# The second layer's gate without a Silu table: exponential, logarithm, exponential on ScalarE, with two weight splits moved

**Trace summary.** How to read it: one execution, slowest core, us unless ns; L and a number is a source line. 1 busy time by engine, 2 the same in 40 slices (tenths; PEclk the granted TensorE clock), 3 DMA queues, 4 the chain that set the end, 5 groups by cost and what they waited for, 6 DMA issues and landing times.

```text
span 371.4 us, 6159 instructions; the slowest of 8 cores (369.0 to 371.4 us)
## 1 busy us (share of the span) xinstructions
PE 351.1 (95%) x2042; PEld 289.3 (78%) x2042; DVE 263.8 (71%) x472; ACT 201.7 (54%) x318; POOL 39.3 (11%) x29
## 2 busy tenths in 40 slices
PE   6799999799989999999999999999999999999894
PEld 5488798687878888888888888898787865588672
DVE  2499499778595787759596776977468737599633
ACT  3694848535635452663546265465285338486922
POOL 2100400005001300500050041220000010000000
PEclk9999999999998999999999999999999999999999
DMA  6995182311210410311050123122305999950001
GB/s 167 293 326 191 57 240 72 115 49 56 67 58 11 159 33 26 109 62 58 1 172 0 58 64 107 59 64 106 114 2 184 288 323 292 315 240 3 0 2 56
DMA packets 12014, 42.72 MB, mean 115 GB/s; under 512 B 1248, under 2 KB 1520, under 8 KB 11856
## 3 DMA queue, kind: packets, MB, share of 16 engines
q1 hardware_dynamic: 11232, 39.35, 32.8%
q0 software_dynamic: 752, 2.99, 2.9%
HBM read 41.81 MB, written 0.52 MB: 114 GB/s over the span
## 4 chain that ended last, share of the span: by engine, by line
PE 76%; DVE 8%; issue 5%; ACT 5%; DMA 3%; SPq 1%; DVEq 1%; ACTq 0%
PE ps L458 15%; PE ps L460 14%; PE ps L459 14%; PE ps L482 6%; PE ps L569 5%; PE ps L743 4%; PE ps L515 3%; DMA x_raw<-x_t 3%; PE ps L483 3%; PE ps L533 2%; PE ps L505 1%; PE ps L779 1%; PE ps L469 1%; PE ps L831 1%; DVE run L1373 1%
## 5 line engine op out<-in xcount | busy, mean ns | idle before, releaser
L458 PE MATMUL ps<-h,w_hi 128*128 128x512 f32 x224 | 90.2, 403 | 0.0
L460 PE MATMUL ps<-h,w_lo 128*128 128x512 f32 x224 | 87.6, 391 | 0.0
L459 PE MATMUL ps<-h,w_hi 128*128 128x512 f32 x224 | 87.4, 390 | 0.0
L437 POOL TENSOR_TENSOR w_lo<-raw,w_hi 128x1024 fp32r<-128x1024 f32 x13 | 32.3, 2495 | 191.5 <-ACT w_hi L915 191.5
L460 PEld LDWEIGHTS ps<-h,w_lo 128*128 128x128 f32 x224 | 42.2, 188 | 9.1
L458 PEld LDWEIGHTS ps<-h,w_hi 128*128 128x128 f32 x224 | 42.2, 188 | 8.5 <-issue 0.2
L459 PEld LDWEIGHTS ps<-h,w_hi 128*128 128x128 f32 x224 | 42.3, 189 | 8.3 <-issue 0.2
L482 PE MATMUL ps<-h,w_hi 128*128 128x384 f32 x128 | 39.8, 376 | 0.1
L915 ACT CAST w_hi<-raw 128x1024 fp32r<-128x1024 f32 x34 | 35.3, 1041 | 1.5 <-PE ps L460 1.5
L483 PE MATMUL ps<-h,w_lo 128*128 128x192 f32 x128 | 32.7, 255 | 0.0
L1248 DVE TENSOR_TENSOR w_lo<-raw,w_hi 128x1024 fp32r<-128x1024 f32 x21 | 25.6, 1220 | 2.3 <-ACT w_hi L915 2.2
(11 more groups left out here) (263 smaller groups left out, 678.7 us busy)
## 6 DMA issues: line engine op xcount, KB each, us to landing
raw<-weights SPq DMA_DIRECT2D x38, 512.0 KB, 3.4
w_q<-weights SPq DMA_DIRECT2D x4, 1024.0 KB, 11.8
x_raw<-x_t SPq DMA_DIRECT2D x7, 512.0 KB, 10.9
raw<-weights SPq DMA_DIRECT2D x1, 2048.0 KB, 12.7
w_gate_late<-weights SPq DMA_DIRECT2D x1, 2048.0 KB, 24.9
w_out<-weights SPq DMA_DIRECT2D x1, 2048.0 KB, 30.6
w_q<-weights SPq DMA_DIRECT2D x1, 2048.0 KB, 15.6
raw<-weights SPq DMA_DIRECT2D x1, 1024.0 KB, 15.2
```

What stands on the lines that cost most here:

```text
L437: pool.tensor_tensor(lo, raw[:, n % RAW_SLOTS], hi.bitcast(F32), ALU.subtract).then_inc(S.w_lo_pool, 1)
L458: pe.matmul(dst, w[0], v[0], start=start, stop=False)
L459: pe.matmul(dst, w[0], v[1], start=False, stop=False)
L460: return pe.matmul(dst, w[1], v[0], start=False, stop=stop)
```

**Starting point.**

| What | Value |
|---|---|
| median of 3 runs | 373.16 us |
| the profiled execution's own time | 372.96 us |
| its span on the slowest core | 371.4 us (all cores 369.0 to 371.4) |
| busy: TensorE matmul | 351.1 us, 95% |
| busy: VectorE | 263.8 us, 71% |
| busy: ScalarE | 201.7 us, 54% |
| granted TensorE clock, mean of a core | 0.987 to 0.996 |

**Reference program.**

```python
def swa_sink_mixer(h, w_in, sinks, w_out):
    proj = h @ w_in
    q, k, v, gate = jnp.split(proj, [D_MODEL, D_MODEL + B_KV_WIDTH, D_MODEL + 2 * B_KV_WIDTH], axis=-1)
    ...
    logits = jnp.einsum('bnqhgd,bnshd->bnhgqs', q, kb) * (B_HEAD_DIM ** -0.5)
    ...
    m = jnp.maximum(jnp.max(logits, axis=-1, keepdims=True), sink)
    e = jnp.exp(logits - m)
    p = e / (jnp.sum(e, axis=-1, keepdims=True) + jnp.exp(sink - m))
    out = jnp.einsum('bnhgqs,bnshd->bnqhgd', p.astype(vb.dtype), vb)
    out = out.reshape(bsz, seq, D_MODEL).astype(h.dtype)
    return (out * jax.nn.silu(gate)) @ w_out
```

**Change tried.** ScalarE no longer applies Silu to a half of the gate, between two table loads. It writes exp(-z), then ln(1 + that), then exp(-that), which is the sigmoid of z, each waiting for the one before; a new VectorE pass (`take_gate`) multiplies this by the projection in PSUM and by `own_rms`. The first half's three passes stand between the first and the last two quads' exponentials. The high parts of the last two weight blocks move from ahead of the last two quads' exponentials to behind the second half's three passes, still ahead of `output_high(0)`; their low parts move from ahead of `late_probs(2)` to behind `gate_output(3)`. `gate_output(0)` and `gate_output(1)` stand earlier in VectorE's order. A column `neg_rms` is added. Both table loads at the end are gone.

```diff
@@ -1143,6 +1144,7 @@
             act.wait_ge(S.halo_folded, 1)
             a.activation(halo_sq[:].rearrange("p k c -> p (k c)"), halo_ps, ACT.Square).then_inc(S.halo_squared, 1)
             act.wait_ge(S.own_rms_ready, 1)
+            a.activation(neg_rms[:], own_rms[:], ACT.Copy, scale=-1.0)
             a.activation(q_rms[:], own_rms[:], ACT.Copy, scale=DH ** -0.5).then_inc(S.q_rms_ready, 1)
             late_high_part(BLK_G + 3)
             act.wait_ge(S.h1_odd, KB // 2)
@@ -1176,10 +1178,15 @@
                 a.copy(q_dim[:, 4 * half:4 * half + 4].rearrange("p k n -> p (k n)"), ps[:, 2 + half, :])\
                     .then_inc(S.q_dim_ready, 1)
 
-            def silu_gates(g):
+            def gate_sigmoids(g):
+
+                c = slice(g * HALF, (g + 1) * HALF)
                 act.wait_ge(S.block_used, BLK_G + 4 * g + 4)
-                a.activation(gate_b[:, g * HALF:(g + 1) * HALF], ps[:, g, :], ACT.Silu, scale=own_rms[:])\
-                    .then_inc(S.gb_ready, 1)
+                a.activation(gate_b[:, c], ps[:, g, :], ACT.Exp, scale=neg_rms[:]).then_inc(S.gate_step, 1)
+                act.wait_ge(S.gate_step, 2 * g + 1)
+                a.activation(gate_b[:, c], gate_b[:, c], ACT.Ln, bias=one_col[:]).then_inc(S.gate_step, 1)
+                act.wait_ge(S.gate_step, 2 * g + 2)
+                a.activation(gate_b[:, c], gate_b[:, c], ACT.Exp, scale=-1.0).then_inc(S.gate_sig_ready, 1)
 
             def exp_logits(qd):
                 heads = range(qd * PER_QUAD, (qd + 1) * PER_QUAD)
@@ -1207,20 +1214,18 @@
             late_high_part(BLK_OUT_B + 5)
             exp_logits(0)
             exp_logits(1)
+            gate_sigmoids(0)
             probs_by_key(0)
             probs_by_key(1)
+            exp_logits(2)
+            exp_logits(3)
+            gate_sigmoids(1)
             late_high_part(BLK_OUT_B + 6)
             late_high_part(BLK_OUT_B + 7)
-            exp_logits(2)
-            exp_logits(3)
-            a.preload_act_table_set("silu_and_others")
-            silu_gates(0)
-            silu_gates(1)
             output_high(0)
             output_high(1)
             output_high(2)
             output_high(3)
-            a.preload_act_table_set("natural_log_exp_and_others")
 
 
             for half in range(2):
@@ -1651,6 +1656,13 @@
                                 row_sum[:, h].unsqueeze(2).broadcast_to([P, PER_QUAD, DH]), ALU.mult)\
                     .then_inc(S.values_scaled, 1)
 
+            def take_gate(g):
+
+                c = slice(g * HALF, (g + 1) * HALF)
+                dve.wait_ge(S.gate_sig_ready, g + 1)
+                v.scalar_tensor_tensor(gate_b[:, c], ps[:, g, :], own_rms[:], gate_b[:, c], ALU.mult, ALU.mult)\
+                    .then_inc(S.gb_ready, 1)
+
             def gate_output(qd):
                 c = slice(qd * PER_QUAD * DH, (qd + 1) * PER_QUAD * DH)
                 dve.wait_ge(S.gb_ready, qd // 2 + 1)
@@ -1675,22 +1687,24 @@
                     late_low_part(BLK_OUT_B + 5)
             sums(0)
             inverse_sums(0)
-            late_low_part(BLK_OUT_B + 6)
-            late_low_part(BLK_OUT_B + 7)
+            take_gate(0)
             late_probs(2)
             scale_values(0)
+            gate_output(0)
             sums(1)
             late_probs(3)
             inverse_sums(1)
-            gate_output(0)
             scale_values(1)
+            gate_output(1)
             scale_values(2)
-            gate_output(1)
             output_low(0)
+            take_gate(1)
+            gate_output(2)
             scale_values(3)
-            gate_output(2)
             output_low(1)
             gate_output(3)
+            late_low_part(BLK_OUT_B + 6)
+            late_low_part(BLK_OUT_B + 7)
             output_low(2)
             output_low(3)
 
```

More of the change, by code:

```diff
@@ L131, in build @@
     q_rms = sb("q_rms", [P, 1])
+    neg_rms = sb("neg_rms", [P, 1])
     neg_max = sb("neg_max", [P, QH])
@@ L275, in build @@
         halo_y_step
-        kb_ready kb_turned kb_swapped vb_scaled vb_turned vb_ready qb_ready qb_turned q_dim_ready gb_ready
+        kb_ready kb_turned kb_swapped vb_scaled vb_turned vb_ready qb_ready qb_turned q_dim_ready gate_step gate_sig_ready gb_ready
         logits_even logits_done biased max_part max_ready sink_shifted sink_exped exped sum_ready inverse_ready
```

**Estimate beforehand.** TensorE was taken to set the pace, except for ScalarE's chain between softmax and projection. The projection's start at about 354.4 against 354.15 gave plus 0.2 us: 373.3 us, range 372.7 to 374.0.

**Outcome.** Change in run time: +0.38%.

The changed kernel takes 374.74 us in the median against 373.31 us for the kernel before, 20 runs each; the ratio is 1.0038 with a 95% interval of 1.0026 to 1.0050, about 1.4 us slower. The forecast was 373.3 us with a range of 372.7 to 374.0.

A forecast was written before the change was run, and what follows sets the result against it.

The forecast's parts named there:

- the projection's first matmul: TensorE's start of the output projection, once the gate pass frees bank 1: about 354.4 against 354.15 before.
- The three dependent passes of the second half: On ScalarE after the exponentials: three passes at 0.70 each, 2.1 in all, from 348.75 to 350.85.
- The gate pass on VectorE: New pass over 512 columns after quad 0's low part: estimated at 0.7 from 0.42 for 256, ending at 354.3.
- the table load of 1.28 us: On ScalarE before the first Silu: its 1.28 given back is spent on four added passes and the casts.
- quad 0's high part: On ScalarE behind the casts, with turned quad 0 already waiting: 352.85 to 353.2, almost where it was.
- the forecast's 0.2: The forecast's sum for the whole change: plus 0.2 us.
- The low parts of the moved weights: Weight splits' low parts: end near 358, before TensorE wants them at 363.
- so what counts is when that first matmul starts: From the projection's first matmul to the end, TensorE runs almost without a gap, so only its start matters.
- The risk named: Dependent passes and gate pass cost more: 0.25 more on each of six, less slack, gives 374.3 us; slower 0.19.

The follow-up runs named there:

- five variants without the long wait: High parts of quads 0 and 1 first (0.9971), move alone (0.9973), new gate alone (1.0031), changed kernel with four (1.0041) or two (1.0199) extra matmuls, against the kernel before.
- a second profile: The changed kernel unaltered, run beside the one with two extra matmuls; ratio 1.0210 to the kernel before.

**Why the prediction was wrong.**

The main cause of the 1.4 us is TensorE's granted clock. The change left TensorE waiting 2.0 us in one piece ahead of the output projection, and after that wait the clock fell to half on some cores (3 of 8 in the profile, 0.51 over 3.5 us on the slowest). There the projection took 13.30 us instead of 11.7. The other 0.24 us is a later start of the projection, on every core. As eight cores run and the slowest counts, most executions pay for such a fall: with 3 cores in 8, an estimate is that 98% have at least one core with it (that core does not always end last).

**The steps that held.** The forecast followed ScalarE pass by pass and put the projection's first matmul at 354.4 against 354.15 before; it came at 354.34. The three dependent passes of the second half were put at 2.1 us and took 2.11. The gate pass on VectorE was put at 0.7 and took 0.74. It was said that the table load of 1.28 us buys nothing in sum, since the added passes and the casts that now stand ahead of quad 0's high part spend it; the chain did grow, by 0.24 us (6.57 to 6.81 from the last gate matmul to the projection) against the forecast's 0.2. That the start was hit to 0.1 us is in part luck: the second half's passes began 0.2 us earlier than forecast (348.55) and quad 0's high part 0.3 earlier (352.54), while 0.24 us passed between the gate pass and the first matmul where the forecast had 0.1. The low parts of the moved weights ended at 357.95, as forecast. TensorE reads the first of them at 360.44 in the kernel before and 362.21 after, earlier than the 363 of the forecast; they came in time all the same.

**The step that failed.** It was said that from the projection's first matmul on TensorE runs almost without a gap, "so what counts is when that first matmul starts". Its 11.7 us were taken as a constant. The forecast had the turned quad 0 waiting for ScalarE's casts, but never added up that TensorE had nothing to do meanwhile: its small work ended at 352.32 and the next began at 354.34. Between the last gate matmul and the projection the waiting grew from 1.71 us (0.29, 0.30, 0.88 and 0.24) to 2.28 (0.26 and 2.02); above all it was gathered into one piece. Missing was a term of 1.6 us on the cores where the clock falls.

**The risk named was the wrong one.** The way to be slower was to be waits between dependent passes that cost more than the Silu row showed, 0.25 us on each. The passes stood 0.09 us apart, and the three took 2.11 us where 2.1 had been summed.

**What shows the cause.** With the high parts of quads 0 and 1 put ahead of the two casts, the wait fell to 0.91 us, the projection took 11.7 us on all eight cores and the time was 0.9971 of the kernel before (0.9933 to 1.0009). With the new gate alone and the weight splits in their old places the projection started even later than in the changed kernel (7.14 us after the last gate matmul), but the waits were 1.23, 0.30 and 0.92 us, and the clock stayed whole on all eight cores: a late start is not the cause. With the move alone VectorE's two splits stood beside the projection just as in the changed kernel, and the clock stayed whole again, with a time of 0.9973 of before (0.9951 to 0.9995); and on core 0 of the changed kernel the clock was down at 353.60, while the splits began at 354.82: the load beside it is not the cause. With two matmuls whose result nobody reads put into the wait of the changed kernel and nothing else altered, the start was the same and none of four cores fell, against one of four in the changed kernel run beside it and three of eight in the first profile (all at a mean granted clock above 0.968); the mean span of such cores was 370.0 against 370.7 us. That comparison rests on few cores. Over all runs, the mean span of such cores moved as the schedule of the projection did, within 0.12 us, in each of the five variants without the long wait (68, 86, 84, 88 and 28 cores); the changed kernel (26 cores) stood 0.88 us above before where its schedule accounts for 0.23.

**What stays open.** No run separates one long wait from a few that stand close together (the changed kernel has 0.26 and 2.02 us). Why only some cores fall after the same wait is not shown either.

The Trainium skill, page "TensorE: Matmul & The Clock Gate", section "HAM oscillation — how this bites in real kernels", describes waits between bursts of matmuls after which the gate halves the clock again. The trace agrees in kind: 1.00 before the wait and 0.51 after it. The waits of its example are 3 to 5 us; here 2.0 us was enough on 4 of 12 cores at a mean clock above 0.968 and not on the other eight.

**The two parts of the change.** Each was run by itself. The move alone starts the projection 0.8 us earlier (5.79 against 6.57), since the exponentials no longer stand behind two casts. The gate alone starts it 0.6 us later (7.14). Together they give 6.81 and the long wait, because the casts fell on the one place of ScalarE's order where TensorE had run out of other work.

**What to carry to other kernels.**

When work is moved on another engine, add up TensorE's own timeline too: not only when the next large group of matmuls starts, but how long the engine waits in one piece ahead of it. Here a wait of 2.0 us cost up to 1.6 us on some cores, and waits up to 1.2 us cost nothing on any core that had the full clock before them; 2.45 us of waiting cut into pieces by small matmuls were free. With eight cores the slowest sets the time, so look at every core: a fall that strikes three of eight costs most executions something.

**What the runs showed of the hardware that was not expected.**

- After the same wait of 2.0 us the granted clock fell on 3 of 8 cores, from the projection's first matmul on (core 0) or 1.3 us after it (core 7), for about 3.4 us. In a second profile it fell on one of four cores that had the full clock before (the projection took 13.08 us there). After waits of 0.24 to 1.23 us it fell in this stretch on none of 32 profiled cores (the kernel before, high parts first, new gate alone, move alone).
- The same second profile has four cores that ran the gate's last matmuls at a granted clock of 0.81. Their wait was 1.22 us, and one of them, core 7, still fell, to 0.53 over 3.4 us; its projection took 14.70 us against 13.38 to 13.39 on the other three. So 1.2 us is no safe length everywhere.
- Two matmuls of 512 float32 columns, 1.7 us of work that nobody reads, ahead of the projection were enough on the four cores that can be compared.
- A float32 matmul of 512 columns is two entries in the profile and takes 0.86 us (four stood as 3.60 us, two as 1.88); I had taken an entry for a matmul.
- The first Silu began 1.30 us after the start of its table load of 1.28 us. The page "ScalarE: Activation LUTs" of the Trainium skill, section "What ACT_TABLE_LOAD costs", gives the same 1.28 us for the load and a drain of about 1.38 us beside it; in the trace no such drain stands between the last exponential (ended 349.65), the load (349.67) and the Silu (350.97).
